# A decoder layer on one core: the low-part score matmul contracts over a head's 64 partitions instead of a zero-padded 128

**Trace summary.** How to read it: one execution, slowest core, us unless ns; L and a number is a source line. 1 busy time by engine, 2 the same in 40 slices (tenths; PEclk the granted TensorE clock), 3 DMA queues, 4 the chain that set the end, 5 groups by cost and what they waited for, 6 DMA issues and landing times.

```text
span 1619.4 us, 18734 instructions
## 1 busy us (share of the span) xinstructions
PE 1585.3 (98%) x7640; PEld 1282.6 (79%) x7640; DVE 651.1 (40%) x916; ACT 450.5 (28%) x699; POOL 128.9 (8%) x141
## 2 busy tenths in 40 slices
PE   6999999999999999999999999999999999999998
PEld 5788888778787888887778888888888888888886
DVE  4162612666754323265636222414224142241426
ACT  5224112655643222154414211111111111111112
POOL 4000000000000002040002101010010100101002
PEclk9999999999999999999999999999999999999999
DMA  7223555323013525132011111111111111111102
GB/s 182 52 47 52 64 106 82 62 40 53 27 27 48 96 78 208 53 91 79 14 39 40 55 50 52 39 52 43 48 52 39 52 43 47 52 39 52 47 31 104
DMA packets 108538, 98.65 MB, mean 61 GB/s; under 512 B 3128, under 2 KB 90680, under 8 KB 108480
## 3 DMA queue, kind: packets, MB, share of 16 engines
q1 hardware_dynamic: 102720, 77.34, 21.2%
q0 software_dynamic: 4464, 15.77, 2.8%
q10 hardware_dynamic: 1296, 4.72, 0.7%
HBM read 89.40 MB, written 8.42 MB: 60 GB/s over the span
## 4 chain that ended last, share of the span: by engine, by line
PE 91%; DMA 2%; DVE 2%; ACT 2%; POOL 1%; issue 1%; SPq 0%; ACTq 0%; DVEq 0%; POOLq 0%
PE ps L1225 28%; PE ps L1226 28%; PE ps L1227 28%; PE ps L1475 2%; PE ps L1424 2%; PE ps L1455 1%; DMA za_dram<-za 1%; PE ps L1456 1%; DMA w_raw<-in_w_in 1%; PE ps L1232 1%; POOL w_lo L390 1%; ACT w_hi L474 0%; POOL rstd L382 0%; POOL ms L379 0%; DVE k L827 0%
## 5 line engine op out<-in xcount | busy, mean ns | idle before, releaser
L816 DVE TENSOR_TENSOR w_lo<-w_raw,w_hi 128x1024 fp32r<-128x1024 f32 (+1 forms) x124 | 151.5, 1222 | 674.2 <-ACT w_hi L474 673.0
L474 ACT ACTIVATE w_hi<-w_raw 128x1024 fp32r<-128x1024 f32 x132 | 139.4, 1056 | 882.8 <-PE ps L1227 868.8
L1225 PE MATMUL ps<-hf_lo,w_hi 128*128 128x512 f32 (+1 forms) x712 | 280.8, 394 | 0.1
L1227 PE MATMUL ps<-hf_hi,w_lo 128*128 128x512 f32 (+1 forms) x712 | 280.4, 394 | 0.0
L1226 PE MATMUL ps<-hf_hi,w_hi 128*128 128x512 f32 (+1 forms) x712 | 280.4, 394 | 0.0
L1225 PE MATMUL ps<-h_lo,w_hi 128*128 128x512 f32 (+1 forms) x456 | 183.7, 403 | 4.7 <-POOL w_lo L390 2.7
L1227 PE MATMUL ps<-h_hi,w_lo 128*128 128x512 f32 (+1 forms) x456 | 179.7, 394 | 0.0
L1226 PE MATMUL ps<-h_hi,w_hi 128*128 128x512 f32 (+1 forms) x456 | 179.4, 393 | 0.0
L1059 DVE TENSOR_TENSOR xr<-ps,xr 128x512 f32<-128x512 f32 x192 | 130.0, 689 | 88.4 <-PE ps L1227 88.4
L1225 PEld LDWEIGHTS ps<-hf_lo,w_hi 128*128 128x128 f32 x712 | 134.1, 188 | 32.1 <-issue 0.3
L1227 PEld LDWEIGHTS ps<-hf_hi,w_lo 128*128 128x128 f32 x712 | 134.1, 188 | 32.0
(11 more groups left out here) (218 smaller groups left out, 2120.7 us busy)
## 6 DMA issues: line engine op xcount, KB each, us to landing
w_raw<-in_w_ffn_in SPq DMA_DIRECT2D x44, 512.0 KB, 3.8
w_raw<-in_w_in SPq DMA_DIRECT2D x33, 512.0 KB, 7.8
w_raw<-in_w_ffn_out SPq DMA_DIRECT2D x22, 512.0 KB, 3.6
x_in<-in_x SPq DMA_DIRECT2D x8, 512.0 KB, 9.8
za_dram<-za ACTq DMA_DIRECT2D x8, 512.0 KB, 10.8
negc<-negc_dram POOLq DMA_DIRECT2D x8, 512.0 KB, 4.9
za_e<-za_dram POOLq DMA_DIRECT2D x8, 512.0 KB, 3.9
w_raw<-in_w_out SPq DMA_DIRECT2D x8, 512.0 KB, 3.6
```

The costliest lines, as they stand in the source:

```text
L474: nc.scalar.activation(w_hi[n % SLOTS][:, 0:w], w_raw[n % RAWS][:, 0:w], ACT.Copy).then_inc(hi_ready, 1)
L816: nc.vector.tensor_tensor(w_lo[n % SLOTS][:, 0:w], w_raw[n % RAWS][:, 0:w], w_hi[n % SLOTS][:, 0:w].bitcast(FP32), ALU.subtract).then_inc( ...
L1225: nc.tensor.matmul(dst, w_h, x_l, start=start, stop=False)
L1227: return nc.tensor.matmul(dst, w_l, x_h, start=False, stop=stop)
```

**Starting point.**

| what | value |
|---|---|
| median of 3 runs | 1621.28 us (1621.26 to 1621.92) |
| the profiled execution's own time | 1621.26 us |
| its span, first to last instruction | 1619.4 us |
| TensorE matmul busy (PE) | 1585.3 us, 98% |
| TensorE weight loads busy (PEld) | 1282.6 us, 79% |
| VectorE busy (DVE) | 651.1 us, 40% |
| ScalarE busy (ACT) | 450.5 us, 28% |
| GpSimd busy (POOL) | 128.9 us, 8% |
| mean granted TensorE clock | 0.997 of full |

**Reference program.**

```python
c = jnp.cumsum(jax.nn.log_sigmoid(f_logit), axis=1).transpose(0, 2, 1)
for i in range(S // Q_BLOCK):            # Q_BLOCK = 128
    q0, q1 = i * Q_BLOCK, (i + 1) * Q_BLOCK
    s = jnp.einsum('bhqd,bhkd->bhqk', q[:, :, q0:q1], k[:, :, :q1]) * dh ** -0.5
    s = s + c[:, :, q0:q1, None] - c[:, :, None, :q1]
    s = jnp.where(mask[None, None], s, -1e30)
    p = jax.nn.softmax(s, axis=-1)
    outs.append(jnp.einsum('bhqk,bhkd->bhqd', p, v[:, :, :q1]))
```

**Modification.** The q-low matmul takes only the own half of both operands, 64 partitions, at offset 0 or 64. The zeros are no longer needed: the memsets, their semaphore and TensorE's wait on it go, and the q-low parts of both heads of a pair share one tile. [...]

```diff
-        q2 = [[place(f"q2_{i}{a}", ((168, 172), (96, 176))[i][a], [P, S], F32R) for a in range(2)] for i in range(2)]
+        q2 = [place(f"q2_{i}", (168, 96)[i], [P, S], F32R) for i in range(2)]
...
-                        nc.vector.scalar_tensor_tensor(out=q2[p % 2][a][own, half_of(h)], in0=ps[own, bank, :], scalar=DH ** -0.5,
+                        nc.vector.scalar_tensor_tensor(out=q2[p % 2][own, half_of(h)], in0=ps[own, bank, :], scalar=DH ** -0.5,
                                                        in1=q1[p % 2][a][own, half_of(h)].bitcast(FP32),
                                                        op0=ALU.mult, op1=ALU.subtract).then_inc(qk_lo, 1)
 
-            for i in range(2):
-                for a in range(2):
-                    other = slice((1 - a) * DH, (2 - a) * DH)
-                    nc.vector.memset(q2[i][a][other, :].bitcast(FP32), 0.0).then_inc(q2_zeroed, 1)
             for g in range(4):
                 qk_lo_of(g)
...
             pe.wait_ge(consts_r, 2)
-            pe.wait_ge(q2_zeroed, 4)
             for u in range(PAIRS * T + 1):
...
-                        q1a, k1a, q2a = q1[p % 2][a], k1[p % 2][a], q2[p % 2][a]
+                        own = slice(a * DH, (a + 1) * DH)
+                        q1a, k1a, q2a = q1[p % 2][a], k1[p % 2][a], q2[p % 2]
...
                             nc.tensor.matmul(dst, q1a[:, tile_of(i)], k1a[:, keys], start=True, stop=False)
-                            last = nc.tensor.matmul(dst, q2a[:, tile_of(i)], k1a[:, keys], start=False, stop=not diagonal)
+                            last = nc.tensor.matmul(dst, q2a[own, tile_of(i)], k1a[own, keys], start=False, stop=not diagonal)
...
-    nc = bacc.Bacc("TRN2", target_bir_lowering=False, num_devices=1, dynamic_dma_scratch_size=8192)
+    nc = bacc.Bacc("TRN2", target_bir_lowering=False, num_devices=1)
```

More of the change, by code:

```diff
@@ L229, in build @@
                                                              sem("z_hi_ready"), sem("z_lo_ready"))
-        qk_done, qk_hi, qk_lo, q2_zeroed, negc_loaded = sem("qk_done"), sem("qk_hi"), sem("qk_lo"), sem("q2_zeroed"), [sem(f"negc_loaded{i}") for i in range(3)]
+        qk_done, qk_hi, qk_lo, negc_loaded = sem("qk_done"), sem("qk_hi"), sem("qk_lo"), [sem(f"negc_loaded{i}") for i in range(3)]
         sc_done, sc_biased, exp_ready, inv_ready, prob_ready = (
```

**After the run.** Slower: a run takes 2.4% more time than it did.

The changed kernel takes 1658.44 us (median of 4 runs, 1658.0 to 1663.44) against 1621.4 us before (1621.26 to 1621.92): 37 us slower, ratio 1.0238, 95% interval 1.0224 to 1.0252. Three further runs of it took 1660.3 to 1661.4 us. The profiled execution is the longest of all, 1663.44 us around a span of 1661.6 us; its rows are read for what each step costs, not for the total.

What follows compares the result with a forecast made beforehand. TensorE's own stream was taken to bound the attention stage: 27.6 us for 80 wide edge pairs plus 3.9 for 16 narrow, less 2.7 of waits, gives +28.8 on 1621.3, 1650.1 us; range 1627 to 1670.

Steps and rivals of the forecast that it cites:

- forecast A: At q-low's edges with 128-row matmuls: gap and exposed load both ways, 0.345 to 0.40 us a pair, 1650 us; chance 0.48.
- the price of an edge pair: One way into and out of the 64-row q-low form: 0.096 + 0.143 + 0.106 = 0.345 us, taken from L1475.
- B: Rival at q-low's edges: gaps only, next load still taken ahead; +15 us, 1636 us; chance 0.22.
- C: Rival: the 64-row q-low form is as free as the 40-column one; 1621 us, within 0.2%; chance 0.14.
- D: Rival: each q-low edge waits until the matmul before has wholly ended, 0.53 us a pair; 1669 us; chance 0.12.
- E: Rival: no cost at q-low's edges and a 64-row load takes half of 0.11 us; 1618 us, faster; chance 0.04.
- The upper end of the sum: Same edge mechanism with q-low's load of 128 columns, 0.106 not 0.055 us: 0.40 a pair, +34 us.
- the right row: Probability-times-v matmuls (L1475) as price of q-low's edges, chosen for their offset of 64 and summing into one PSUM place.
- The waits that are covered: TensorE's attention-stage waits for the low part of q and neg_max, 1.9 + 0.8 = 2.7 us, taken off the cost.
- the granted clock stays 1.00: Expected sign in the new profile's attention stage; pauses lowering the clock were named as a way the forecast fails.
- Parts 2 and 3: Four memsets leave VectorE, hidden in 1.60 us idle before the first scores, and one q2 buffer per pair: 0 each.

Runs made afterwards that it cites:

- e1: The kernel before with only the q-low matmul's two slices (64 partitions instead of 128), memsets, tiles, wait and scratch setting kept: 1659.9 us, ratio 1.0226.
- e2: The changed kernel with, per head, all q-high matmuls first, then all q-low, then the mask (64 stretches instead of 96): 1643.48 us, ratio 1.0121.
- e5: The changed kernel with q-high of both heads first, then q-low of both heads in turn, then both masks (32 stretches): 1625.69 us, ratio 1.0021.
- e3: The kernel before with q-low of head 0 over 64 partitions, head 1 keeping the padded 128: 1636.73 us, ratio 1.0083.
- e7: The kernel before with the 40-column forget-logit matmuls in plain float32 instead of float32r, at the origin: 1640.21 us, one run.
- e9: The kernel before with the 40-column forget-logit matmuls in plain float32 and their output at offset 64: 1642.17 us, one run.
- e4: The kernel before with q-low of head 0 over 96 partitions, head 1 keeping 128: 1621.96 us, ratio 1.0000.
- e8: The kernel before, but in tiles 3 to 7 both heads' 64-partition q-low matmuls come first, in turn, behind the probability-times-v matmuls: 1619.47 us, ratio 0.9984.

**Why the prediction held, and where it was short.**

The direction and the mechanism at the edges held, and the time lies in the stated range of 1627 to 1670 us. The size fell short, +28.8 forecast and +37 measured: 1658.44 us is also just above the 1642 to 1658 that forecast A gave itself. Two steps account for it, the price of an edge pair, which was too small, and the granted clock, which was to stay at 1.00 and did not.

**The edges (forecast A).** Right as a mechanism: gap and exposed load at both edges. e1 puts the whole cost on the slices, and e2 shows that it goes with the number of stretches; in e5 the number of stretches and the work on both halves change together. B (loads still ahead) fails by the load rows after, C by the result, D because a pair costs 0.39 and not 0.53, E by the result.

**The price of an edge pair.** Mis-sized: the sum took 0.345 us as it stood at L1475, and 0.39 was measured. The term that was too small is the exposed load of q-low, taken at the 0.055 of L1475's 64 columns: the q-low step grew by 0.20, a gap of 0.09 and a full load of 0.106, where the sum had 0.143. The upper end of the sum, 0.40, with a full 128-column load exposed, was the better value. A 128-column block of head 1 took 0.33 us before and takes 0.62 after, from the timeline of TensorE after:

```profile
473.70 0.28 PE L1451 MATMUL ps<-k,q 128*128 128x128 f32 x1
...
474.32 0.45 PE L1221 MATMUL ps<-h_lo,w_hi 128*128 128x512 f32 x1
```

against the projection's start of 443.82 and this one before:

```profile
443.49 0.27 PE L1455 MATMUL ps<-k,q 128*128 128x128 f32 x1
```

That is 0.29 us for a pair. The pairs then come to 80 x 0.39 + 16 x 0.29 = 35.8 us.

**Why L1475 was the right row.** This was luck in part. It was chosen for its offset of 64 and for the summing into one place. The offset has no part in it: rows 0 to 63 cost the full price (e3). And plain float32 alone is enough to make gaps like those of L1475 (e7, e9). The transposes (L1424), plain float32 over the full 128*128, show the exit as well: the projection matmul behind them takes 0.32 us (455.13 to 455.45) where 0.234 is the step of the stream. So the exit needs no narrow form; L1475 itself in float32r was not run. That its price would lie near that of a change to 64 rows was not to be known from the rows.

The runs show no one rule for forms smaller than the whole array: the 64-row form cost 0.39 us for a way in and out beside 384-column matmuls and 0.29 beside 128-column ones, the 96-row form nothing (e4, ratio 1.0000), and the 40-column form in float32r goes in and out with no gap, 0.231 us a step. What tells them apart is not shown.

**The waits that are covered.** 2.7 us were taken off; 1.9 + 0.6 + 0.5 = 3.0 went. e3 tests pairs and waits almost without the clock, whose mean stays at 0.997. Its trace has no more wait for q or prob and 0.5 us for neg_max, so 1.9 + 0.5 + 0.3 = 2.7 went: 40 x 0.39 + 8 x 0.29 - 2.7 = 15.2 us; measured 14.7 to 15.3 (1636.73 against 1622.04 and 1621.4).

**The clock.** Missed: "the granted clock stays 1.00" was wrong, though it was named as what would break the forecast. The mean of the whole span falls from 0.997 to 0.994 in three of the four runs and 0.992 in the profiled one. Of a span of 1656.5 us, 0.003 is 5 us; of 1661.6 us, 0.005 is 8 us. Pairs less waits, 32.8, and 5 make 38 against 37 measured; 32.8 and 8 make 41 against the 41.3 by which the profiled stage grew. The windows of the profile after show where it happens, stretches at a lower granted clock in the middle of TensorE's work (the 0.83 behind the busy times):

```profile
290.00:300.00 10.00, 9.32 (x35) 6.51 (x35) 4.75 (x18) 5.04 (x14) 0.00 (x0) 0.83 0.42 56
...
310.00:320.00 10.00, 10.00 (x59) 7.55 (x58) 5.62 (x11) 6.51 (x12) 0.00 (x0) 0.83 0.32 49
```

Shorter windows of the second stretch show the fall from 1.00 to 0.50:

```profile
313.00:313.50 0.50, 0.50 (x3) 0.37 (x2) 0.47 (x2) 0.50 (x1) 0.00 (x0) 1.00 0.00 0
313.50:314.00 0.50, 0.50 (x4) 0.43 (x5) 0.47 (x2) 0.34 (x2) 0.00 (x0) 0.72 0.00 0
314.00:314.50 0.50, 0.50 (x4) 0.50 (x3) 0.50 (x1) 0.00 (x0) 0.00 (x0) 0.50 0.00 0
```

At 0.50 a 512-column projection matmul takes 0.43 us from start to start instead of 0.234:

```profile
295.21 0.63 PE L1223 MATMUL ps<-h_hi,w_lo 128*128 128x512 f32 x1
295.64 0.63 PE L1221 MATMUL ps<-h_lo,w_hi 128*128 128x512 f32 x1
```

The starts of both traces, set side by side turn by turn, split the 41.3 us. The score blocks took 46.0 us and take 80.8, 34.8 more, which is the pairs less the waits inside them. The rest of the stage, which the change leaves alone, took 163.2 us and takes 169.7. In all but six turns it takes what it took before, to within 0.05 us, or 0.9 less where a wait for q is gone. The six turns with a low clock, at about 293, 312, 435, 462, 507 and 517 us, take 1.2 to 1.6 us more each, some 9 in all, once the waits for q that two of them lose are allowed for.

What brings the clock down is not shown. One such stretch lies right behind the first scores of the stage, where TensorE has waited 1.2 us for k; e2, e3, e5 and e8 have this one too, and so has e4, where no pair costs anything, so it needs no edges. Further ones in the attention stage, five after the change and three in e1, come in the middle of work (TensorE is busy for all of 310 to 320 us) and stand only in these two traces, those with 96 pairs. That makes the many short pauses at the edges the likely cause of these, but it isn't a plain count: e2, with 64 pairs, has none of them, and the mean clock of e5's runs (32 pairs), 0.994 to 0.998 and mostly 0.996, is no higher than that of e3's (48 pairs), 0.997. The means are 0.992 to 0.995 in the runs with 96 pairs, 0.995 to 0.997 with 64 and 0.995 to 0.998 in the kernel before.

**Parts 2 and 3.** Right: with the scratch size they are together nothing that shows (e1). VectorE's last wait before the first scores grew from 1.60 us to 4.80, so the memsets were hidden as forecast:

```profile
287.56 2.85 DVE L827 TENSOR_TENSOR k<-ps,k 64x512 fp32r<-64x512 f32 x4 [4.80 <-ACT k L592]
```

That the stage starts 0.9 us later (290.46) can't be put down to these parts: the first score matmul starts at 289.72 in e1 and at 291.01 in e3, which both keep the memsets.

**What to carry to other kernels.**

In this kernel a matmul over half the rows of the array cost as much as one over all of them (0.23 us for a 512-column one inside a stretch, e2), and going into and out of that form cost about 0.39 us a time; padding a 64-partition operand with zeros to 128 beside 128-row matmuls was cheaper (1621.4 us against 1658.44), and so was padding it to 96 (for head 0 alone 1621.96 against 1636.73). If 64-row matmuls are used, put them in few long stretches (64 instead of 96 took 15 us off), work both halves of the rows in turn so that two go for one (0.42 us for two), and lay the stretch against an edge that is there already (e8, 1619.47 us). Before taking a row as a price, ask which of its several differences makes the gap: steps like those of L1475 (0.32 in, 0.34 us out) come with plain float32 alone (e7).

**What the runs showed of the hardware.**

48 matmuls over rows 0 to 95 took what they take over all 128 rows (ratio 1.0000, e4); over rows 0 to 63 they did not (1.0083, e3). Plain float32 in the 40-column form brings a gap of 0.09 us at its entry and an exposed weight load behind its exit (a step of 0.34 us, e7) that float32r in the same form does not (steps of 0.231 us). Two 512-column matmuls on rows 0 to 63 and 64 to 127 take 0.42 us together between 128-row matmuls (e5), as long as one. Two such matmuls on the same rows take 0.66 us (e2). The granted clock can fall while TensorE works without a wait: after the change it went from 1.00 at 313.0 us to 0.50 at 314.0, a mean of 0.83 of full from 310 to 320 us, where TensorE is busy for 10.00 of 10.00 us, and at 0.50 a 512-column step takes 0.43 us instead of 0.234.
